# Two layers of a hybrid decoder on one core: norms applied by columns behind the turn, stages opened by block and closed by tile

## Chip, cores and metric
One core of a Trainium2 chip runs the whole kernel in one launch. The time is device microseconds of that core, the median of several executions; lower is better.

## The reference
x has 256 tokens of 1024 channels, in float32. Each of two layers does, with six rows of 1024 numbers (shift, scale, gate, twice) that come from `silu(c) @ w_mod[l] + b_mod[l]`:

```
h = rms_norm(x, norm_mix_g[l]) * (1 + sc1) + sh1
x = x + g1 * hybrid_mixer(h, ...)         # 3 kinds of attention, gates, one output projection
h = rms_norm(x, norm_ffn_g[l]) * (1 + sc2) + sh2
x = x + g2 * f(h)                         # layer 0: dense SwiGLU, D_FF 2816
                                          # layer 1: top 2 of 8 expert SwiGLUs, D_FF 3584
```

`rms_norm(x, g) = x * rsqrt(mean(x*x) + 1e-6) * g`. A last RMSNorm follows. The router picks two of eight experts for each token from `h @ w_router`, with a softmax over the two values picked.

## The kernel before
Every weight passes in units of 128 x 1024 floats (512 KB): SyncE's queue loads one into a ring of six buffers (`raw`), ScalarE copies it rounded (`w_hi`, line 901, 970 in the dense stage), VectorE subtracts for the rest (`w_lo`, lines 1534, 1672), and TensorE multiplies three times, high by high, high by low and low by high (`product`, lines 1123 to 1125). `w_hi` and `w_lo` have three buffers. The units of `w_mod` are not split: VectorE multiplies each by one number of silu(c) per partition and adds it to `mod` (line 1544). `mod` so holds partial sums over 128 partitions; `sum_part` (line 1290) sums a stretch of 512 columns with a product with ones that leaves the row in every partition, and ScalarE copies it (838) or VectorE folds the gain in (1551). Twelve such sums lie among the mixer's operations in layer 0, eight in layer 1, four in the start.

The stages are: start (the first part of w_mod, the first norm), mixer 0, dense stage, mixer 1, routing and experts, the last norm. The order of a mixer's work is written out by `mixer_ops`: projections, twenty attention tasks t (a head pair and a token tile each), merges and the output projection; `Plan` puts the mod units and sums among them, and each engine walks the same list in order. For the tasks t of 0 to 7 GpSimd works out an RMSNorm factor with ten instructions (`rstd`, lines 632 to 638, and a copy, 819) while VectorE's stream waits for it at `norm_out` (1627).

Between stages the norm is made by tokens: ScalarE squares x (847), VectorE does thirteen small steps (`rstd`), then two passes over each 128 x 512 block (1518, 1520); TensorE turns each block (`turn`, 1139), ScalarE rounds it into `ht_hi` (894) and VectorE makes `ht_lo` (1527). Only when all of `ht_lo` is there does the next stage's first product start, a whole unit at a time. The dense stage first clears four PSUM banks with products by zero (1296). The routing (1715 to 1739) works between the last norm and the first gather of an expert's tokens (1400).

## Time and profile before

| | us |
|---|---|
| median of 3 runs | 2026.11 (2024.59 to 2026.83) |
| the profiled execution: its own time | 2026.35 |
| its span in the trace | 2024.6 |
| TensorE busy in the span | 1882.7 (93%) |
| VectorE, ScalarE, GpSimd busy | 1549.8, 1229.3, 108.2 |
| experts (first product to the end of the span) | 1024.3 to 2024.6 |

TensorE's busy time is the largest, so the reader should look for the stretches in which it is idle, and for those in which its granted clock is the lower of its two levels (0.50 in the rows). In the timeline a row gives the start, the time, the engine (with q: its queue issuing a DMA; PEld: a weight load), the line, the tiles and, in brackets, how long the engine had been idle and what released it.

### The profile page before, as it was taken

The page shows a single profiled execution, that of the slowest core. Times are in us where ns is not written, and L with a number is a line of the kernel's source. Part 1 is how long each engine was busy: PE and PEld are TensorE (multiplying, and loading weights), DVE is VectorE, ACT ScalarE, POOL GpSimd, SP SyncE. Part 2 cuts the span into 40 slices and gives each one's busy share as a digit, 9 for nine tenths or more (in the row PEclk, how much of TensorE's full clock was granted, in tenths as well). Part 3 has the DMA queues.
Part 4 walks back from the last instruction along what each step waited for, and adds up shares of the span by engine and source line. Part 5 has one row for each costly group of instructions (what it writes and reads, how often), then busy time and mean ns, then how long its engine had stood idle before and what let it go on. Part 6 is the DMA issues. An engine that isn't in the chain of part 4 may idle for free.

```text
span 2024.6 us, 30586 instructions
## 1 busy us (share of the span) xinstructions
PE 1882.7 (93%) x9934; PEld 1586.2 (78%) x9934; DVE 1549.8 (77%) x1915; ACT 1229.3 (61%) x1548; POOL 108.2 (5%) x189
## 2 busy tenths in 40 slices
PE   2799999989997989998699999999999999999997
PEld 1678987779996779876488888888888888888885
DVE  6765768555556755675779898998989989899998
ACT  1445444445553444444368787787877878788785
POOL 1243000000000430000000000000000000000000
PEclk9899999989997989999889999999999999999999
DMA  7965768446663754674579999998999999999993
GB/s 260 314 197 158 218 194 273 153 147 186 186 203 119 235 161 135 184 230 148 176 250 382 331 379 373 328 382 319 385 347 358 378 326 382 346 359 377 329 379 134
DMA packets 327636, 542.64 MB, mean 268 GB/s; under 512 B 20419, under 2 KB 140025, under 8 KB 327561
## 3 DMA queue, kind: packets, MB, share of 16 engines
q1 hardware_dynamic: 318786, 536.42, 77.1%
q10 hardware_dynamic: 8552, 5.15, 0.9%
q8 instruction: 44, 0.72, 0.1%
q14 instruction: 30, 0.25, 0.0%
q0 software_dynamic: 224, 0.10, 0.0%
HBM read 540.51 MB, written 1.09 MB: 268 GB/s over the span
## 4 chain that ended last, share of the span: by engine, by line
PE 83%; DVE 8%; POOL 3%; issue 2%; DMA 2%; ACT 2%; SPq 0%; DVEq 0%; POOLq 0%; ACTq 0%
PE ps L1123 25%; PE ps L1125 24%; PE ps L1124 24%; PE ps L1400 2%; PE ps L1271 1%; DMA raw<-in_w_mod 1%; DVE w_lo L1534 1%; PE ps L1226 1%; PE ps L1378 1%; PE ps L1290 1%; DVE mod L1544 1%; POOL stat L637 1%; DMA raw<-in_w_in 1%; PE ps L1246 1%; ACT w_hi L901 1%
## 5 line engine op out<-in xcount | busy, mean ns | idle before, releaser
L1747 DVE TENSOR_TENSOR e_lo<-e_raw,e_hi 128x1024 fp32r<-128x1024 f32 x672 | 786.9, 1221 | 33.0 <-ACT e_hi L1009 16.2
L1009 ACT ACTIVATE e_hi<-e_raw 128x1024 fp32r<-128x1024 f32 x672 | 704.6, 1062 | 160.6 <-PE ps L1125 160.5
L1123 PE MATMUL ps<-e_hi,xg_hi 128*128 128x512 f32 x896 | 355.2, 396 | 1.4 <-issue 1.4
L1125 PE MATMUL ps<-e_hi,xg_lo 128*128 128x512 f32 x896 | 350.0, 391 | 0.0
L1124 PE MATMUL ps<-e_lo,xg_hi 128*128 128x512 f32 x896 | 349.7, 390 | 0.0
L1534 DVE TENSOR_TENSOR w_lo<-raw,w_hi 128x1024 fp32r<-128x1024 f32 x184 | 219.6, 1200 | 105.4 <-ACT w_hi L901 101.1
L1123 PE MATMUL ps<-ht_hi,w_hi 128*128 128x256 f32 x864 | 252.0, 292 | 10.1 <-DVE w_lo L1534 10.0
L1124 PE MATMUL ps<-ht_lo,w_hi 128*128 128x256 f32 x864 | 247.5, 286 | 0.0
L1125 PE MATMUL ps<-ht_hi,w_lo 128*128 128x256 f32 x864 | 247.4, 286 | 0.0
L901 ACT ACTIVATE w_hi<-raw 128x1024 fp32r<-128x1024 f32 x184 | 188.6, 1034 | 66.0 <-PE ps L1125 52.5
L1125 PEld LDWEIGHTS ps<-e_hi,xg_lo 128*128 128x128 f32 x896 | 168.7, 188 | 36.3
L1123 PEld LDWEIGHTS ps<-e_hi,xg_hi 128*128 128x128 f32 x896 | 168.9, 188 | 35.0 <-issue 1.6
L1124 PEld LDWEIGHTS ps<-e_lo,xg_hi 128*128 128x128 f32 x896 | 168.9, 189 | 33.4
L1123 PEld LDWEIGHTS ps<-ht_hi,w_hi 128*128 128x128 f32 x864 | 169.0, 196 | 17.3 <-DVE w_lo L1534 11.1
L1123 PE MATMUL ps<-e_hi,he_hi 128*128 128x512 f32 x448 | 174.9, 390 | 1.4 <-DVE he_lo L1752 1.4
L1125 PE MATMUL ps<-e_hi,he_lo 128*128 128x512 f32 x448 | 174.4, 389 | 0.0
L1124 PE MATMUL ps<-e_lo,he_hi 128*128 128x512 f32 x448 | 174.3, 389 | 0.0
L1124 PEld LDWEIGHTS ps<-ht_lo,w_hi 128*128 128x128 f32 x864 | 169.1, 196 | 1.2 <-issue 0.2
L1123 PE MATMUL ps<-w_hi,ht_hi 128*128 128x512 f32 x384 | 162.2, 422 | 7.5 <-DVE w_lo L1534 3.5
L1125 PEld LDWEIGHTS ps<-ht_hi,w_lo 128*128 128x128 f32 x864 | 168.8, 195 | 0.0
L1124 PE MATMUL ps<-w_lo,ht_hi 128*128 128x512 f32 x384 | 154.1, 401 | 0.0
L1125 PE MATMUL ps<-w_hi,ht_lo 128*128 128x512 f32 x384 | 153.6, 400 | 0.0
(226 smaller groups left out, 2358.4 us busy)
## 6 DMA issues: line engine op xcount, KB each, us to landing
e_raw<-in_w_exp_gate SPq DMA_DIRECT2D x224, 512.0 KB, 5.4
e_raw<-in_w_exp_up SPq DMA_DIRECT2D x224, 512.0 KB, 5.9
e_raw<-in_w_exp_down SPq DMA_DIRECT2D x224, 512.0 KB, 5.3
raw<-in_w_in SPq DMA_DIRECT2D x136, 512.0 KB, 5.1
raw<-in_w_mod SPq DMA_DIRECT2D x96, 512.0 KB, 5.1
raw<-in_w_ff_gate SPq DMA_DIRECT2D x22, 512.0 KB, 4.7
raw<-in_w_ff_up SPq DMA_DIRECT2D x22, 512.0 KB, 4.2
raw<-in_w_ff_down SPq DMA_DIRECT2D x22, 512.0 KB, 4.4
```

The costliest lines, as they stand in the source:

```text
L637: step(E.tensor_scalar(t, y, y, a_, ALU.mult, ALU.mult))
L901: A(unit_view(w_hi, u.hl, u), unit_view(raw, u.raw, u), copy).then_inc(high_done, 1)
L1009: A(e_hi[:, hl, :], e_raw[:, slot, :], copy).then_inc(e_high, 1)
L1123: mm(dst, lhs[0], rhs[0], start=start, stop=False)
L1124: mm(dst, lhs[0], rhs[1], start=False, stop=False)
L1125: return mm(dst, lhs[1], rhs[0], start=False, stop=stop)
L1226: last = mm(dst, qkt[rows, pair % 2, m, (NT - 1 - i) * P:(NT - i) * P], qkt[rows, pair % 2, 3 + m, 0:K], start=True, stop=pair < 7)
L1246: last = pe.transpose(flat_scores(half)[:, at_:at_ + P], prob[:, half, m * S + kb * P:m * S + (kb + 1) * P], ident[:])
L1271: last = mm(dst, prob_t[:, half, at_:at_ + P], vals[:, kb, col:col + width], start=s_ == 0, stop=s_ == len(steps) - 1)
L1400: last = mm(ps[:, banks[kb // 4], (kb % 4) * P:(kb % 4 + 1) * P], src[:, i, kb * P:(kb + 1) * P], pick[:, i, :], start=i == 0, stop=i == N ...
L1534: TT(unit_view(w_lo, u.hl, u), unit_view(raw, u.raw, u), unit_view(w_hi, u.hl, u).bitcast(F32), ALU.subtract).then_inc(low_done, 1)
L1747: TT(e_lo[:, k % HE, :], e_raw[:, k % RE, :], e_hi[:, k % HE, :].bitcast(F32), ALU.subtract)\
```

## The change
The mod units of the first part are taken half by half, scale first. Where a norm's scale and shift are wanted, `sum_columns` makes them as columns (channel on the partition), eight products with one column of ones; eight of the twelve row sums of mixer 0 and all four of the start go. x itself is turned, by a product with a diagonal matrix that holds the tokens' norm factors (`turn_x`); ScalarE then scales and shifts each 128-channel block with two per-partition numbers (`norm_high`), rounds it, and VectorE makes the low half (`norm_low`). `first_two` runs the next stage's first two units block by block as the blocks come, and both are split before the norm. The last two units of an output projection, and of the dense stage, are summed token tile by token tile. Squares are taken by halves of 512 columns, x is loaded after the second unit, GpSimd's factor takes eight instructions, the bias loads for the second and third attention kinds go to t = 2 on ScalarE's queue, the gains are loaded as columns on GpSimd's queue, and the routing reads PSUM directly, compares in one instruction and leaves its weights until after the first gather. For the experts the tokens by rows are still needed: GpSimd multiplies x by the scale row and VectorE finishes it (`by_token`).

```diff
+def row_part(l, part, n):
+
+
+    return (part, n) in ((1, 0), (1, 1), (2, 2), (2, 3)) or l == 1 and part > 0
 
...
         self.tasks = self.scores = 0
         start = mod_ops(0, 0, w)
-        self.segment("start", start[:8] + [("gain", None, dict(src="norm_mix_g", l=0))] + start[8:12] +
-                     [("x", None, {})] + start[12:])
+        self.segment("start", start[:2] + [("x", None, {})] + start[2:])
...
+
+        SH2, A2 = mod[:, 0, 0:D], mod[:, 0, D:2 * D]
+
+        SCALES = ((0, 1), (2, 0), (0, 1), (2, 0))
+        SHIFTS = ((0, 0), (1, 1), (0, 0), (1, 1))
+
+        XT = ((2, 3, 4, 5), (2, 3, 4, 5), (6, 7, 4, 5), (2, 3, 4, 5))
+        SUMS = ((6, 7), (6, 7), (6, 5), (6, 7))
...
+        def rstd(step, TS, y, h, t):
+
+
+            step(TS(y.bitcast(I32), h.bitcast(I32), -0.5, float(0x5F3759DF - (1 << 22)), ALU.mult, ALU.add))
+            for _ in range(2):
+                step(TS(t, y, y, h, ALU.mult, ALU.mult))
+                step(TS(y, t, 1.5, y, ALU.subtract, ALU.mult))
+            step(TS(t, y, y, h, ALU.mult, ALU.mult))
+            return TS(y, t, 1.5, y, ALU.subtract, ALU.mult)
...
+                    h, y = stat[:, SS:SS + 1], stat[:, SR:SR + 1]
+                    step(g.tensor_scalar(h, h, 0.5 / (2 * HD), 0.5 * EPS, ALU.mult, ALU.add))
+                    rstd(step, g.tensor_scalar, y, h, stat[:, 26:27]).then_inc(sub_rstd, 1)
+
+            with nc.allow_non_contiguous_dma(reason="gains as columns"):
+                for n, g_ in enumerate((norm_mix_g[0], norm_ffn_g[0], norm_mix_g[1], norm_ffn_g[1])):
+                    pool.dma_start(gcol[:, n, :], g_.rearrange("(kb p) -> p kb", p=P)).then_inc(gcol_landed, 16)
...
+            pool.wait_ge(misc_read, plan.part_ready[1, 2])
+            for i in range(NT):
+                pool.wait_ge(x_ready, 8 + NT + i + 1)
+                for half in range(2):
+                    c_ = slice(half * 512, (half + 1) * 512)
+                    g.tensor_tensor(htok[:, i, c_], x[:, i, c_], A2[:, c_], ALU.mult).then_inc(x_scaled, 1)
+
+            pool.wait_ge(x_ready, 12)
...
+            def norm_high(n):
+
+
+                def rounded(kb):
+                    act.wait_ge(xt_scaled, KB * n + kb + 1)
+                    A(ht_hi[:, kb, :], scaled[:, kb % 4, :], copy).then_inc(hx_high, 1)
+
+                act.wait_ge(col_ready, 2 * n + 2)
+                for kb in range(KB):
+                    act.wait_ge(xt_done, 2 * KB * n + 2 * (kb | 1) + 2)
+                    if kb >= 4:
+                        act.wait_ge(hx_low, KB * n + kb - 3)
+                    at_ = (kb % 2) * S
+                    A(scaled[:, kb % 4, :], ps[:, XT[n][kb // 2], at_:at_ + S], ACT.Identity,
+                      bias=mcol[:, n, 1, kb:kb + 1], scale=mcol[:, n, 0, kb:kb + 1]).then_inc(xt_scaled, 1)
+                    if kb:
+                        rounded(kb - 1)
+                rounded(KB - 1)
...
+            def bias_of_b_and_c():
+
                 r = 2 * A_HEADS
-                act.dma_start(bias[:, r + gr:r + G * B_HEADS:G, :], toeplitz(r + gr * B_HEADS, B_HEADS))\
-                    .then_inc(bias_landed, 16)
-            act.dma_start(bias[:, N_BIAS:N_BIAS + 1, :], toeplitz(N_BIAS, 1)).then_inc(bias_landed, 16)
+                for gr in range(G):
+                    act.dma_start(bias[:, r + gr:r + G * B_HEADS:G, :], toeplitz(r + gr * B_HEADS, B_HEADS))\
+                        .then_inc(bias_late, 16)
+                act.dma_start(bias[:, N_BIAS:N_BIAS + 1, :], toeplitz(N_BIAS, 1)).then_inc(bias_late, 16)
...
                         pair, i = tasks[a["t"]]
+                        if (l, a["t"]) == (0, 2):
+                            bias_of_b_and_c()
...
                     elif kind == "turn_merged":
-                        turn_high(1 + 3 * l, 0.5)
+                        turn_high(l, 0.5)
+                    elif kind == "out" and a["n"] == 1 and a["k0"] == 2:
+                        for i in range(NT):
+                            act.wait_ge(x_ready, 8 * l + i + 1)
+                            squares(i, 0, hh if l else None)
+
+                for i in range(NT):
+                    if l == 0:
+                        dense_high(i)
+                    act.wait_ge(x_ready, 8 * l + NT + i + 1)
+                    squares(i, 1, hh if l else None)
...
+                opening = plan.segments["mix1"][0]
+                high(opening[0])
+                for i in range(NT):
+                    for half in range(2):
+                        act.wait_ge(x_ready, 4 + 2 * i + half + 1)
+                        squares(i, half)
+                        if (i, half) == (0, 0):
+                            high(opening[1])
...
+                if n == 0:
+                    act.wait_ge(units_done, plan.split_n)
+                    act.wait_ge(low_done, plan.split_n)
+                    unit(0, 0, 0)
+                    unit(0, 0, 1)
+                    norm_high(3)
+                    act.wait_ge(router_raw, 1)
+                    A(ft[:], ps[0:NE, 7, 0:S], copy).then_inc(router_copied, 1)
+                    for i in range(NT):
+                        act.wait_ge(h_ready, 2 * i + 2)
+                        A(hh[:, i, :], htok[:, i, :], copy).then_inc(hh_done, 1)
+                for j in range(2 * (n == 0), 5):
                     unit(0, 0, j)
                 gathered(e0 + 1)
+                if n == 0:
+                    act.wait_ge(route_exp_in, 1)
+                    A(route[:, 0, :, 1:2], route[:, 0, :, 0:1], ACT.Exp).then_inc(route_exp, 1)
...
+            def sum_columns(n, j):
+
+
+                part, half = (SCALES, SHIFTS)[j][n]
+                if n == 0:
+                    pe.wait_ge(mod_used, 8 * (j + 1))
+                else:
+                    pe.wait_ge(mod_used, 16 * (3 * (n // 2) + part + 1))
+                if SUMS[n][j] == 7:
+                    pe.wait_ge(misc_read, plan.last_misc["start" if n == 0 else f"mix{n // 2}"])
+                for kb in range(KB):
+                    c0 = half * D + kb * P
+                    last = mm(ps[:, SUMS[n][j], j * KB + kb:j * KB + kb + 1], mod[:, part, c0:c0 + P], ones[:, 0:1],
+                              start=True, stop=True)
+                last.then_inc(col_sums, 1)
+
+            def turn_x(n):
+
+
+                pe.wait_ge(diag_made, NT * (n + 1))
+                for kb in range(KB):
+                    for j in range(2):
+                        if XT[n][kb // 2] == SUMS[n][j]:
+                            pe.wait_ge(col_ready, 2 * n + 1 + j)
+                    for i in range(NT):
+                        at_ = (kb % 2) * S + i * P
+                        mm(ps[:, XT[n][kb // 2], at_:at_ + P], x[:, i, kb * P:(kb + 1) * P], diag[:, i, :],
+                           start=True, stop=True).then_inc(xt_done, 1)
...
+            def first_two(n, banks, weights):
+
+
+                for kb in range(KB):
+                    pe.wait_ge(hx_low, KB * n + kb + 1)
+                    for bank, (wh, wl) in zip(banks, weights):
+                        last = product(ps[:, bank, 0:S], (wh[:, kb, :], wl[:, kb, :]),
+                                       (ht_hi[:, kb, :], ht_lo[:, kb, :]), kb == 0, kb == KB - 1)
+                        if kb == KB - 1:
+                            last.then_inc(units_done, 1)
...
+                        if kind == "out" and a["n"] == 1 and a["k0"] >= KB - 4:
+
+                            closing.append((a["k0"], wh, wl))
+                            for i in range(NT * (len(closing) == 2)):
+                                tok = slice(i * P, (i + 1) * P)
+                                for k0, ch, cl in closing:
+                                    for k in range(nk):
+                                        last = product(ps[:, i, 0:width],
+                                                       (hi[:, k0 + k, tok], lo[:, k0 + k, tok]),
+                                                       (ch[:, k, :], cl[:, k, :]), False, k0 + k == KB - 1)
+                                    if i:
+                                        last.then_inc(units_done, 1)
+                                if i == 0:
+                                    last.then_inc(tile0_done, 1)
+                            continue
                         for i in range(NT):
                             if kind == "out" and a["n"] == 0 and a["first"]:
...
+                def last_downs(k):
+
+
+                    for j in range(2):
+                        pe.wait_ge(low_done, dense_slots(k + j)[3] + 1)
+                    for i in range(NT):
+                        tok = slice(i * P, (i + 1) * P)
+                        for j in range(2):
+                            pe.wait_ge(d_low, FB - 1 + j)
+                            hl = dense_slots(k + j)[1]
+                            for n in range(2):
+                                cols = slice(n * 512, (n + 1) * 512)
+                                last = product(ps[:, 2 * i + n, :], (act_hi[:, j, tok], act_lo[:, j, tok]),
+                                               (w_hi[:, hl, cols], w_lo[:, hl, cols]), False, j == 1)
+                                if j == 1 and not (i and n):
+                                    last.then_inc(d_tile0, 1)
+                            if i and j == 0:
+                                last.then_inc(units_done, 1)
+                    last.then_inc(units_done, 1)
+
...
-                down(k + 2, FB - 2)
-                down(k + 3, FB - 1, stop=True)
+                pe.wait_ge(d_prod, FB - 1)
+                sum_columns(2, 0)
...
+            def norm_factors(n):
+
+
+                y, h, t = [stat[:, c:c + NT] for c in (RS, SQ, TMP)]
+                dve.wait_ge(sq_done, 4 * n + 4)
+                step(STT(h, h, 0.5 * EPS, stat[:, SQ + NT:SQ + 2 * NT], ALU.add, ALU.add))
+                newton(y, h, t)
-                    norm_factor(n)
+                    dve.wait_ge(xt_done, 2 * KB * n)
+                else:
                 for i in range(NT):
+                    TS(diag[:, i, :], ident[:], stat[:, RS + i:RS + i + 1], None, ALU.mult).then_inc(diag_made, 1)
...
+            def scales(n):
+                dve.wait_ge(gcol_landed, 16 * 2 * DEPTH)
+                dve.wait_ge(col_sums, 2 * n + 1)
+                STT(mcol[:, n, 0, :], ps[:, SUMS[n][0], 0:KB], 1.0, gcol[:, n, :], ALU.add, ALU.mult).then_inc(col_ready, 1)
+
+            def shifts(n):
+                dve.wait_ge(col_sums, 2 * n + 2)
+                V.tensor_copy(mcol[:, n, 1, :], ps[:, SUMS[n][1], KB:2 * KB]).then_inc(col_ready, 1)
+
+            def by_token(i, half):
+
+
+                c_ = slice(half * 512, (half + 1) * 512)
+                dve.wait_ge(x_scaled, 2 * i + half + 1)
+                STT(htok[:, i, c_], htok[:, i, c_], stat[:, RS + i:RS + i + 1], SH2[:, c_], ALU.mult, ALU.add)\
+                    .then_inc(h_ready, 1)
+
+            def norm_low(n):
+
+
+                for kb in range(KB):
+                    if n == 3 and kb in (2, 4, 6):
+                        by_token((kb - 2) // 4, (kb // 2 - 1) % 2)
+                    dve.wait_ge(hx_high, KB * n + kb + 1)
+                    TT(ht_lo[:, kb, :], scaled[:, kb % 4, :], ht_hi[:, kb, :].bitcast(F32), ALU.subtract)\
+                        .then_inc(hx_low, 1)
...
                     elif kind == "turn_merged":
-                        turn_low(1 + 3 * l, 0.5)
+                        turn_low(l, 0.5)
+                        scales(2 * l + 1)
                     elif kind == "out" and a["last"]:
+                        if l == 0 and a["n"] == 1:
+                            dense_low(0)
...
+                scales(2)
+                use(plan.segments["mix1"][0][0])
+                dve.wait_ge(misc_read, plan.part_ready[0, 2])
                 for i in range(NT):
-                    if i == 0:
-                        dve.wait_ge(d_tile0, 1)
-                    else:
-                        dve.wait_ge(units_done, dense_split0 + 3 * FB)
                     for n in range(2):
+                        if i and n:
+                            dve.wait_ge(units_done, dense_split0 + 3 * FB)
+                        else:
+                            dve.wait_ge(d_tile0, 2 * i + n + 1)
                         cols = slice(n * 512, (n + 1) * 512)
                         step(TT(upd[:], ps[:, 2 * i + n, :], G2[:, cols], ALU.mult))
...
-                dve.wait_ge(e_consts, 4)
-                L = route[:, 5]
-                step(V.tensor_copy(L, ps[:, 7, 0:NT * NE].rearrange("p (i e) -> p i e", i=NT)))
+                logits = [ps[:, 7, NE * i:NE * (i + 1)] for i in range(NT)]
                 for i in range(NT):
-                    step(V.max(top_v[:, i, :], L[:, i, :]))
-                    step(V.max_index(top_i[:, i, :], top_v[:, i, :], L[:, i, :]))
+                    step(V.max(top_v[:, i, :], logits[i]))
+                    step(V.max_index(top_i[:, i, :], top_v[:, i, :], logits[i]))
+                dve.wait_ge(e_consts, 3)
                 step(V.tensor_copy(top_f[:], top_i[:]))
+                step(TT(route[:, 1:3], iota_s[:, 0, 0:NE].unsqueeze(1).unsqueeze(1).broadcast_to([P, 2, NT, NE]),
+                        top_f[:, :, 0:2].rearrange("p i j -> p j i").unsqueeze(3).broadcast_to([P, 2, NT, NE]),
+                        ALU.is_equal))
+                TT(table[:, 1, :, 1:NE + 1], route[:, 1], route[:, 2], ALU.add).then_inc(member_done, 1)
...
+            for u in units[12:]:
+                use(u)
+            opening = plan.segments["mix0"][0]
+            use(opening[0])
+            shifts(0)
+            use(opening[1])
+            norm_low(0)
             small_parameters()
             mixer(0)
```

## Rows read from the trace of the kernel before

**Rows 1.** Windows: length; busy PE, PEld, DVE, ACT, POOL; clock, DMA share, GB/s.
```profile
0.00:58.30 58.30, 12.07 (x26) 5.40 (x26) 37.61 (x60) 10.14 (x17) 11.15 (x21) 0.89 0.82 267
411.00:426.00 15.00, 5.93 (x23) 3.75 (x22) 12.90 (x30) 5.59 (x11) 0.00 (x0) 0.62 0.03 3
616.00:635.00 19.00, 5.79 (x22) 3.62 (x20) 16.63 (x33) 6.39 (x10) 4.73 (x4) 0.59 0.06 24
987.00:1024.20 37.20, 19.52 (x88) 15.25 (x86) 26.56 (x64) 13.76 (x18) 2.43 (x4) 0.60 0.23 71
```

**Rows 2.** Waits of TensorE: releaser, us in total, times, longest.
```profile
PE ps L1290 <- DVE mod L1544: 28.1, 1, 28.1
PE ps L1280 <- DVE o_tok L1627: 14.6, 7, 4.0
```

**Rows 3.** Timeline, start: start us, us, what, [idle before <- releaser].
```profile
31.86 5.46 DVE L1544 SCALAR_TENSOR_TENSOR mod<-raw,cs,mod 128x1024 f32<-128x1024 f32 x4 [2.55 <-DMA raw<-in_w_mod]
44.80 8.45 SPq L698 DMA_DIRECT2D raw<-in_w_in  x4
58.34 0.58 PE L1123 MATMUL ps<-ht_hi,w_hi 128*128 128x256 f32 x1 [7.10 <-DVE w_lo L1534]
66.52 0.40 PE L1123 MATMUL ps<-w_hi,ht_hi 128*128 128x512 f32 x1
```

**Rows 4.** DMA issues: size, median us to landing.
```profile
cond<-in_c ACTq DMA_DIRECT2D x1, 4.0 KB, 2.3
```

**Rows 5.** Groups by form: shapes, count, busy us, mean ns, idle before.
```profile
L919 ACT ACTIVATE qkt<-ps 128x256 f32<-128x256 f32 x64 | 24.4, 382 | 70.5 <-PE ps L1125 70.5
L948 ACT ACTIVATE prob<-prob,stat 128x256 f32<-128x256 f32 x28 | 14.0, 502 | 26.1 <-DVE stat L1585 26.1
L1684 DVE TENSOR_TENSOR act_lo<-act_t,act_hi 128x256 fp32r<-128x256 f32 x22 | 9.2, 420 | 0.5 <-ACT act_hi L982 0.5
```

**Rows 6.** Chain that ended last, one gather of the experts: start us, us.
```profile
1139.11 3.53 PE ps L1400 x32
```

**Rows 7.** Timeline, a row sum in the first mixer.
```profile
351.82 1.10 PE L1290 MATMUL ps<-mod,ones 128*128 128x512 f32 x2 [0.31 <-DVE ot_lo L1632]
```

**Rows 8.** Timeline, GpSimd's norm factors and TensorE behind them.
```profile
95.13 1.15 POOL L634 TENSOR_SCALAR stat<-stat 128x1 f32<-128x1 f32 x1
100.65 0.18 POOL L819 COPY stat<-stat 128x1 f32<-128x1 f32 x1
101.36 0.45 PE L1280 MATMUL ps<-ident,o_tok 128*128 128x128 f32 x1 [4.02 <-DVE o_tok L1627]
```

**Rows 9.** Timeline, ScalarE's queue issuing bias loads.
```profile
41.69 3.71 ACTq L885 DMA_DIRECT2D bias<-bias_rows  x3
```

**Rows 10.** Timeline between the first mixer and the dense stage.
```profile
413.99 1.06 ACT L847 ACTIVATE merged<-x 128x1024 f32<-128x1024 f32 x1 [0.30 <-DVE x L1659]
419.18 1.11 PE L1139 MATMUL ps<-ident,merged 128*128 128x128 f32 x4 [6.84 <-DVE merged L1520]
435.50 0.42 DVE L1680 TENSOR_TENSOR act_t<-silu_g,ps 128x256 f32<-128x256 f32 x1 [4.61 <-PE ps L1125]
```

**Rows 11.** Timeline between the dense stage and the second mixer.
```profile
621.78 1.06 ACT L847 ACTIVATE merged<-x 128x1024 f32<-128x1024 f32 x1 [1.75 <-DVE x L1703]
627.38 1.12 PE L1139 MATMUL ps<-ident,merged 128*128 128x128 f32 x4 [10.06 <-DVE merged L1520]
643.94 0.40 PE L1123 MATMUL ps<-w_hi,ht_hi 128*128 128x512 f32 x1
```

**Rows 12.** Timeline between the second mixer and the experts.
```profile
994.59 1.11 PE L1139 MATMUL ps<-ident,merged 128*128 128x128 f32 x4 [6.81 <-DVE merged L1520]
1011.99 0.17 DVE L1732 COPY route<-table 128x16 f32<-128x16 f32 x1
1015.78 3.65 PE L1400 MATMUL ps<-pick,hh 128*128 128x128 f32 x16 [1.26 <-DVE pick L1763]
```

**Rows 13.** Groups by form: table loads in the dense loop.
```profile
L970 ACT ACT_TABLE_LOAD x10 | 12.8, 1283 | 0.2
```

404 lines of the change are left out of this document (189 added, 215 removed).

## Prediction
> **What bounds the kernel now.** I read the stages first, then who made TensorE wait, then the timeline of each seam. The windows [rows 1] show TensorE busy for only 12.07 of the first 58.30 us, 5.93 of 15.00 between mixer 0 and the dense stage, 5.79 of 19.00 between the dense stage and mixer 1, and 19.52 of 37.20 ahead of the experts, at a granted clock of 0.60 there. That is 86 us of idle time in four places, and a good part of what runs in them runs at the lower clock. The waits say the same by releaser: 28.1 us once on the partial sums of `mod`, and 14.6 us in seven pieces on the attention output behind GpSimd's factor [rows 2]. In the expert stage no row of waits is left but one of issue, so a microsecond taken from a seam should be a microsecond of the whole. I therefore work out when each seam ends in the new order, and take the rest of the time as it is. Four windows, mixer 0 and mixer 1 are touched; the tail behind the experts is not.
>
> **The start: 66.5 to 51.5, 15 us.** Before, mod units end at 31.86 + 5.46 = 37.3, the first w_in loads are issued only at 44.80 (behind the gain load, which waits for the row sums), the first product runs at 58.34 and the value units begin at 66.52 [rows 3]. In the new order nothing stands between the mod and the w_in loads, so both opening units land behind the last mod unit, at about 37.5: the four last mod units took 5.46 us on VectorE [rows 3], 1.37 each, and loads keep about that pace. Taken off is one 512 KB gain load (1.3 us by that pace). Added are four loads of 1024 elements of 4 bytes. One such load, `cond`, landed in 2.3 us with everything before it idle [rows 4], so each may cost the stream nothing or up to 1 us; I take 1.5 for the four (0 to 4). Last mod done: 37.3 − 1.3 + 1.5, near 37; since the vector for the bias no longer sits among the last four, 36 to 37, I take 36.3. Eight column products follow. Each is two instructions with 128-column weights; a gather has 32 instructions of that kind in 3.53 us at the upper clock [rows 6], 0.11 each, and 16 in 3.65 us at the lower [rows 12], 0.23 each. TensorE has been idle, so 16 x 0.23 = 3.7: 40.0. The other eight sums and `turn_x` lie earlier, beside the mod loads. ScalarE then does a block in one scaled instruction (0.50, the nearest row has 256 columns and a per-partition number) and one rounding (0.38), less about 0.1 that each overlaps [rows 5]: 0.8 a block, VectorE's 0.42 beside it. TensorE takes six products of 256 columns a block: before, the 48 products of such a pair ran from 58.34 to 66.5, 8.2 us with a part at the lower clock [rows 3]. First block ready 41.7, so 41.7 + 8.0 = 49.7. The third unit is not split ahead: ScalarE does the small parameters and a table load of 1.28 [rows 13], then its copy, VectorE its subtraction, about 2 us after TensorE is ready: 51.5. Ends: 18 if loads keep up, 10 if the small elements delay them and the third unit's split comes late. The Trainium skill ("DMA: Bandwidth & Descriptors", Rules for kernel authors) says that a non-contiguous last dimension becomes one descriptor for each element, and speaks so against these column loads. By its measured floor of about 10.5 ns a packet (section Bandwidth) 4096 over 16 engines are an estimate of 2.7 us; the sum above with that would be 1.2 us smaller.
>
> **Mixer 0: sums gone, 8 us.** One row sum is two instructions, 1.10 us with some overlap at its end, and some of them have a small wait beside them [rows 7]. Eight go: 8 x 0.9 = 7.2, and 0.8 of waits. In that stage TensorE is what ends it, so I count all of it (6.9 to 8.9). The columns of `sum_columns(1, 0)` come while TensorE waits for `ht_low` at the turn of the merge: nothing, and 1.8 (16 x 0.11) if that cover is gone.
>
> **Bias loads at t = 2: 2 us lost.** Four DMA issues stand ahead of task 2's exponential on ScalarE. Three of them took 3.71 us of its queue [rows 9], say 5 for four. Queued behind are the exponential, then `w_hi` of the next units; TensorE has one or two units split, 3 to 5 us of work. So 2 us, between 0 and 5. Their 2.5 MB then share the DMA engines with the weights, which the start is relieved of.
>
> **GpSimd's factor in both mixers: 7 us.** Ten instructions become eight: the product by −0.5 (1.15) and the copy (0.18) go [rows 8], 1.5 with their gaps. TensorE waited seven times, 14.6 us in all, the longest 4.02 [rows 2, 8]. Each wait shrinks by the smaller of 1.5 and itself, which is 9 us at most; some of it VectorE's queue behind the wait gives back, so 6, and 1 for the clock, since a wait of 4.02 is followed by products at the lower level. Ends: 2 and 12.
>
> **Mixer 0 to dense: 5 us.** TensorE ended at 419.18 − 6.84 = 412.34 [rows 10]. x is complete at 413.99 as before: the last tile's two VectorE steps still follow the last product. The squares are half as wide (−0.4), the steps of the factor about the same, and one diagonal (0.3 each, two of them) replaces two passes over 512 columns (about 0.7 each, by 0.42 for 256 [rows 5]): the first turn starts near 417.8 in place of 419.18. Sixteen products of x of two instructions each are 32 x 0.215 = 6.9 us at the lower clock, 3.5 at the upper. The chip's clock rises in some such stretches and not in others: the gather of rows 12 is at the lower all along, the pair of units in rows 3 came out of it. I take 5.9 for the turn, 423.7. The products by zero are gone. ScalarE's 0.8 a block and TensorE's 1.7 a pair of blocks keep pace, so the last block is ready at 425.6, before TensorE wants it. 48 products at the upper clock are 5.7 (the lower would be 10): 429.5. Before, the same point is the end of VectorE's wait at 435.50 [rows 10]. That is 6; I take 5, since part of the pair may run slow. If the clock stays low through the whole turn: turn end 424.7, the pair 7.8, gain 3. Ends 3 and 6.5. The weights: both opening units are split beside the norm (cover 412 to 417), and each would cost 2.3 if it came behind, as in the kernel before.
>
> **Dense to mixer 1: 6.5 us.** TensorE ended at 627.38 − 10.06 = 617.32, the last squares began at 621.78, the value units at 643.94 [rows 11]. `sum_columns(2, 0)` ahead of the last two units puts 1.8 on TensorE (16 x 0.11), less 0.4 for a split that is no longer late. But the first PSUM bank is complete three quarters of the two units ahead of the end, so VectorE's eight passes of 0.7 begin at about 615.0 and end at 620.8, 0.9 earlier; squares half as wide 0.4, diagonal 0.8: first turn at 624.5 (before 627.4). Then 6.1 for the turn and 5.8 for the pair: 636.4, a gain of 7.5; I take 6.5, ends 4.5 and 8.
>
> **Mixer 1 to experts: 6 us.** TensorE ended at 994.59 − 6.81 = 987.78, the member table was there at 1011.99 + 0.17, the gather began at 1015.78 [rows 12]. New: first turn at 993.2, its end at 999.3 to 1000.1; the last block is ready at 1002, the router's 24 products finish at 1002.5 (1005.2 at the lower clock); copy and turn 1.1; member table 1.6 behind (two maxima, two indices, a cast, a comparison and a sum, at about 0.2 each) where it took about 5; ten small products 2.3; VectorE's three steps and two picks 1.2: gather at 1009 to 1011.5. GpSimd's four products of x by the scale row are new to this trace; between 0.7 (VectorE's time for 512) and 3 us each they lie in the 987 to 999 that the norm takes anyway. I take 6, ends 4.2 and 7.2. The gather and the cold products behind it stay.
>
> **Sum.** 15 + 8 − 2 + 7 + 5 + 6.5 + 6 = 45.5 us. From the profiled execution's own 2026.35 that is 1980.9; the median of the runs shown is 0.24 lower and its spread 2.2, so it makes no difference. The bounds add up to 60.6 and 25.6, 1966 and 2001.
>
> **Rivals.** *The clock stays low through every turn.* For it: the gather's 0.23 an instruction from start to end [rows 12]. Against: the pair of rows 3 left it within its 8.2 us. It costs 2 to 3 us at each of three seams: 1989. *The first mixer gives the start back.* DMA share in the start is already 0.82 [rows 1], and 3.5 MB of bias must still come; if the weights' ring runs dry where the bias loads are, 10 us of the start's 15 are lost: 1991. For it, the third unit's and later loads; against, the ring's six buffers and the earlier begin. *Slower than before: table loads in the norm.* Per block ScalarE now alternates Identity (scale and shift as columns) and Copy. In the dense loop each load of a table takes 1.283 and there are ten at one line alone, where two kinds of function alternate [rows 13]. If Identity and Copy needed different tables it would be two loads a block, 16 a norm, 64 in four norms: 82 us, so 2026.35 − 45.5 + 82 = 2063. It decides from 36 loads on, more than one in every two instructions. Against it: Copy needed no load between exponentials and tanh in the mixers. The Trainium skill ("ScalarE: Activation LUTs", Table sets: the hidden batching unit) has identity and copy in every table set; by that rule none of the 64 comes and the sum stands.
>
> **Numbers.** Forecast 1980.9 with 0.66, its own range 1972 to 1989; low clock 0.14; given back 0.12; table loads 0.04; 0.04 for a mishap I don't name, half slower. The range of 8 in 10 is 1968 to 1996: all of the forecast, nearly all of the two milder rivals. A measurement of this kernel can tell 0.2%, 4 us. Slower by more than that: 0.05; within: 0.02; faster: 0.93.
>
> **What would show it.** Start: SyncE issues w_in before 30, value units begin at 50 to 53; if later, see whether DMA or the column sums released ScalarE's first block. Mixer 0: four row sums (eight instructions) in it, no wait above 2.6 behind GpSimd. Seams: idle plus turn 11 us from the last product to the first of the pair, and at most one table load in a norm. Routing: the member table within 2 us of the first maximum, the gather 21 to 24 us behind mixer 1's last product (before 28.0). The forecast is wrong if the first mixer takes over 340 us from its value units to its end, or if ScalarE shows more than 4 table loads in the norms.

## The result and the profile after

The changed kernel takes 1999.66 us (median of 4 runs, 1999.11 to 2001.92), the kernel before 2025.35 in the same comparison: a ratio of 0.9876, with a 95% interval of 0.9863 to 0.989. It is faster by 25.7 us where 45.5 were forecast, and it lies outside the range of 1968 to 1996. The profiled execution took 2001.92, its span is 2000.0 (before 2024.6).

Read by stages, from one TensorE mark to the next in both traces, in us:

| stretch | before | after | gain | forecast |
|---|---|---|---|---|
| start to the value units | 66.52 | 52.68 | 13.8 | 15 |
| value units to mixer 0's last product | 345.8 | 353.2 | −7.4 | 9.5 |
| from there to the dense stage's first unit ready | 23.1 | 17.2 | 5.9 | 5 |
| from there to mixer 1's first scores | 218.8 | 213.7 | 5.1 | 6.5 |
| mixer 1, to its last product | 333.5 | 329.1 | 4.4 | 3.5 |
| from there to the gather | 28.0 | 25.2 | 2.8 | 6 |

(The 9.5 of mixer 0 is 8 for the sums, less 2 for the bias loads, and half of GpSimd's 7.) The experts behind the gather take 1008.8 us before and 1008.9 after. So the start and two of the seams (the stretches between two stages) came, the last seam by half, and 17 of the 21 us that are missing are missing in one stage: mixer 0 became longer, though eight row sums of TensorE's had left it.

These are the windows of the changed kernel that answer to [rows 1]: the opening up to the first product (44 us now, 58 before) and the three seams, in the same columns:

```profile
0.00:44.04 44.04, 12.06 (x67) 10.64 (x67) 27.80 (x36) 8.09 (x17) 12.41 (x23) 0.89 0.93 303
405.90:420.90 15.00, 11.60 (x79) 11.52 (x80) 8.41 (x27) 8.61 (x22) 0.00 (x0) 0.77 0.17 47
609.60:628.60 19.00, 14.02 (x93) 13.34 (x94) 11.43 (x27) 10.53 (x23) 4.72 (x4) 0.82 0.20 57
965.70:999.60 33.90, 21.37 (x118) 19.25 (x117) 22.30 (x50) 16.19 (x29) 6.75 (x8) 0.65 0.15 47
```

TensorE is now busy for 11.60 of the 15.00 us at the end of mixer 0, where it had 5.93. Mixer 0 as one window, first the kernel before, from 66.5 to 412.3:

```profile
66.50:412.30 345.80, 327.24 (x1912) 274.24 (x1910) 232.46 (x378) 153.89 (x277) 46.79 (x80) 0.98 0.68 210
```

and the changed kernel, with the waits of TensorE in that window (releaser, us in total, times, longest) and the row in which the longest wait ends:

```profile
52.70:405.90 353.20, 327.15 (x1913) 277.18 (x1913) 232.99 (x377) 154.86 (x281) 39.89 (x64) 0.96 0.68 211
...
PE ps L1411 <- DVE o_tok L1821: 9.4, 3, 3.8
PE ps L1198 <- DVE w_lo L1723: 4.7, 6, 1.5
PE ps L1411 <- DVE o_tok L1816: 4.3, 1, 4.3
PE ps L1402 <- issue: 3.3, 3, 2.0
...
348.36 0.45 PE L1411 MATMUL ps<-ident,o_tok 128*128 128x128 f32 x1 [4.35 <-DVE o_tok L1816]
```

TensorE's idle time in the stage grew from 18.6 to 26.0 us. Its busy time stayed at 327, though eight row sums of about 0.9 us had left and only sixteen short column products had come (1.8 us by the forecast's price): what was left ran slower, at a granted clock of 0.96 after 0.98. A wait of 4.35 us that the kernel before did not have stands ahead of the turn of task 19's output (`o_tok`, L1816). VectorE's timeline says why:

```profile
336.00 2.48 DVE L1733 SCALAR_TENSOR_TENSOR mod<-raw,cs,mod 128x1024 f32<-128x1024 f32 x2
338.39 1.22 DVE L1723 TENSOR_TENSOR w_lo<-raw,w_hi 128x1024 fp32r<-128x1024 f32 x1
...
342.75 1.22 DVE L1723 TENSOR_TENSOR w_lo<-raw,w_hi 128x1024 fp32r<-128x1024 f32 x1
343.89 1.28 DVE L1733 SCALAR_TENSOR_TENSOR mod<-raw,cs,mod 128x1024 f32<-128x1024 f32 x1
345.09 0.28 DVE L1826 TENSOR_TENSOR ot_lo<-ps,ot_hi 128x128 fp32r<-128x128 f32 x1
345.29 1.21 DVE L1723 TENSOR_TENSOR w_lo<-raw,w_hi 128x1024 fp32r<-128x1024 f32 x1
346.42 1.28 DVE L1733 SCALAR_TENSOR_TENSOR mod<-raw,cs,mod 128x1024 f32<-128x1024 f32 x1
347.62 0.60 DVE L1816 TENSOR_SCALAR o_tok<-ps,stat 128x64 f32<-128x64 f32 x2
...
338.00:348.00 10.00, 4.86 (x25) 3.52 (x24) 9.83 (x14) 1.96 (x3) 0.00 (x0) 1.00 0.84 276
```

In the 10 us before the turn VectorE is busy for 9.83 and TensorE for 4.86. Its 0.6 us for the output stand behind two `mod` instructions and two splits.

The mod units are there because of the row sums that are not. `mixer_ops` spreads one list, mod units and row sums together, over the slots of the mixer. With the list shorter by nine entries and the slots the same, 46 of the 48 mod units moved: from task 17's scores to the end stood 11 mod units and 4 row sums before, and 14 mod units after. A row sum is work of TensorE; a mod unit is 1.28 us of VectorE. The last mod unit of the mixer ends at 346 before and at 352.5 after, though the stage began 14 us earlier.

### The profile page after: what moved, and what is told of

Its sections match the earlier page's. It is cut to its first block, busy times and chain, and to the rows that moved or that the text cites. A ratio compares the mean times of both kernels' runs of the same rounds, so it can differ in the third digit from the quotient of the medians.

```text
span 2000.0 us, 30976 instructions
## 1 busy us (share of the span) xinstructions
PE 1884.7 (94%) x10098; PEld 1604.0 (80%) x10098; DVE 1533.5 (77%) x1905; ACT 1242.6 (62%) x1607; POOL 105.3 (5%) x165
## 4 chain that ended last, share of the span: by engine, by line
PE 84%; DVE 7%; issue 3%; POOL 2%; ACT 2%; DMA 1%; ACTq 0%; SPq 0%; DVEq 0%
PE ps L1198 25%; PE ps L1200 24%; PE ps L1199 24%; PE ps L1552 2%; DVE mod L1733 1%; PE ps L1402 1%; PE ps L1357 1%; PE ps L1529 1%; DVE w_lo L1723 1%; DMA raw<-in_w_mod 1%; POOL stat L667 1%; PE ps L1239 1%; PE ps L1377 1%; ACT w_hi L962 1%; DVE merged L1842 1%
```

## The experiments

All times are medians; the kernel before took 2024.7 to 2026.0 in these comparisons.

**The places of the mod units.** The removed entries stay in the list as empty places.

```
-    todo = [o for (ml, part) in mods for o in mod_ops(ml, part, w)]
+    todo += ops_[:16] + [sums_.get(n, None) for n in range(4)]
+    todo.insert(len(todo) - 8, None)
...
-            woven += todo[done:upto]
+            woven += [o for o in todo[done:upto] if o is not None]
```

> The changed kernel, with nine empty places in the list of what is woven into mixer 0: where the kernel before had its eight row sums and its gain load, nothing is issued, and the 48 mod units stand again where they stood before. Theory W (the places of the mod units are what mixer 0 lost; those of tasks 17 to 19 and of the last gates make VectorE late for task 19's output): the idle time of 4.35 us in front of the last turn_out goes below 1, the clock no longer falls there, the end of the mixer comes 5 to 8 us earlier, the whole is 1992 to 1995. Theory C (the row sums were cover, and taking them out opens a wait of the same length wherever the units stand): the end of mixer 0 moves by less than 1.5 us, the whole is 1998 to 2001.

Measured: 1990.99 us (0.9836, 0.982 to 0.9853), 8.7 faster than the changed kernel with not one instruction more or less. The whole mixer and the wait at its end, in the profile of this run:

```profile
53.20:393.80 340.60, 321.92 (x1913) 273.11 (x1913) 232.38 (x377) 155.75 (x282) 40.37 (x64) 0.97 0.71 219
...
337.69 0.30 PE L1418 MATMUL ps<-ident,o_tok 128*128 128x128 f32 x1 [1.99 <-DVE o_tok L1823]
```

The stage takes 340.6 in place of 353.2. Of the 12.6 us, 7.3 are idle time (26.0 to 18.7) and 5.2 are busy time of the same 1913 instructions, that is, clock. About two of the 12.6 belong to the execution: in the profile of e5 below, where mixer 0 is the changed kernel's, the stage takes 350.9. The wait went from 4.35 to 1.99, not below 1 as expected: VectorE still has a split and other steps ahead of task 19's output. The waits behind the norm steps of tasks 0 to 7 fell too, from 9.4 to 6.3 us. That the places cost most of what is missing is shown, since nothing else differs (theory W against theory C); how much of it each wait caused is not.

**The sums themselves.** On top of that, eight idle sums.

```
+    [sums_.get(n, ("idle_sum", None, dict(part=..., l=..., n=n))) for n in range(4)]
...
+                    elif kind == "idle_sum":
+                        act.wait_ge(mod_mm, a["nth"] + 1)
+                        A(ps[:, 7, :], ps[:, 7, :], copy).then_inc(misc_read, 1)
```

> As e1, but in eight of the nine places TensorE again does a row sum (its result is not used) and ScalarE again takes 128x512 out of the bank. Theory W says that the sums themselves cost what the forecast said, 8 x 0.9 = 7.2 us on top of e1 in mixer 0, so that this kernel stands near the changed one, 1998 to 2003. Theory C: the sums cost less than 3 us on top of e1, since TensorE has to wait there anyway.

Measured: 2002.09 us, 11 more than e1 (its runs go from 1998.3 to 2004.2); in the profiles mixer 0 ended 9.9 us later. The forecast's 8 us for the eight sums was right, if a little low. They were taken back in the same stage by where the rest then stood.

With the sums and the old places both there, mixer 0 takes 350.2 us (53.5 to 403.7), 4.4 more than in the kernel before, where the forecast had it 1.5 shorter. So these 6 us are missing for another reason than the places: the bias loads cost 3.2 in place of 2, and the 3.5 of GpSimd's factor did not come, as told below; the rest is of the size by which executions differ.

**The bias loads.** They go from ScalarE's queue to SyncE's, at task 2's place.

```
-                        if (l, a["t"]) == (0, 2):
-                            bias_of_b_and_c()
...
+                    if (name, kind, a.get("t")) == ("mix0", "scores", 2):
+                        sp.wait_ge(bias_rows, 16)
+                        for gr in range(G + 1):
...
+                            sp.dma_start(to, ...).then_inc(bias_late, 16)
```

> The changed kernel, with the four bias loads of branches B and C issued by SyncE, at task 2's place in the order of its weight loads, in place of ScalarE ahead of task 2's exponential. If ScalarE's queue is what they cost (5.6 us of issue in front of the exponential), 3 us come back between the scores of task 2 and of task 3 and stay to the end of mixer 0: 1996 to 1997.5. If their 2.5 MB on the DMA engines are the cost, nothing comes back, or the weights of tasks 3 to 5 are late instead: 1999 to 2002.

Measured: 2000.3 us, no difference. By the scores of each task in the two profiles it is 3.7 us behind the changed kernel at task 2, 2.9 ahead at task 4, and 3.3 ahead from task 9 to task 19; mixer 0's last product is only 0.2 earlier. Two stretches of its tail, with the clock in the third column from the end:

```profile
345.00:360.00 15.00, 14.80 (x54) 12.01 (x55) 5.99 (x8) 5.65 (x8) 0.00 (x0) 0.80 0.59 181
...
380.00:393.00 13.00, 13.00 (x60) 10.87 (x60) 6.16 (x9) 4.80 (x6) 0.00 (x0) 0.87 0.41 128
```

The wait of 4.38 us for `o_tok` stayed, and behind it these stretches were granted 0.80 and 0.87: 15 x 0.20 + 13 x 0.13 = 4.7 us, where the changed kernel lost 1.7 after its wait (12 us at 0.86). That is 3.0 more, and it is where the lead was lost. How large the lead was is less sure: in e5's profile, where these loads stand on ScalarE's queue as well, the scores of tasks 9 and 19 come 1.7 us earlier than in the changed kernel's. So the loads cost between 1.7 and 3.3 us at their place on ScalarE. On SyncE's queue they brought a new wait: ScalarE waited 8.5 us for the load of a weight, and TensorE 5.1 us behind it.

**GpSimd's factor, made by VectorE.** The eight steps run on VectorE, at the place of the norm step (L1821).

```
-            sub_norms(0)
...
+                        step(TS(h, h, 0.5 / (2 * HD), 0.5 * EPS, ALU.mult, ALU.add))
+                        rstd(step, TS, y, h, stat[:, 26:27]).then_inc(sub_rstd, 1)
                         dve.wait_ge(sub_rstd, 8 * l + a["t"] + 1)
```

> The changed kernel, with the eight steps of the factor of tasks 0 to 7 done by VectorE ahead of its own norm step, in both mixers, and none of them by GpSimd. Theory L (a step of GpSimd of 128x1 cannot run while VectorE works on two operands in SBUF, so its chain waits for two to four of VectorE's 1.2 us instructions whatever its own count): on VectorE the eight steps take about 1.6 us in all, the waits of TensorE for o_tok behind them (9.4 us in mixer 0, 6.4 in mixer 1) fall to under 4 in sum, and VectorE has room for 2 x 8 x 1.6 = 26 us (it is busy 0.66 of these stretches): 8 to 12 us faster, 1988 to 1992. Rival (count): the time is the number of steps, GpSimd has them in parallel to VectorE's queue, and taking them in line costs VectorE 1.6 us a task: 0 to 8 us slower, 2000 to 2008.

Measured: 2001.82 us (1997.7 to 2003.6), in the rival's range, with executions too far apart to tell it from no change. The eight steps took 2.0 us in all, but the wait is no shorter, 11.3 us in mixer 0 and 7.6 in mixer 1, where the changed kernel has 9.4 and 6.4. VectorE in that run, from the sum of squares to the norm step:

```profile
77.70 1.22 DVE L1721 TENSOR_TENSOR w_lo<-raw,w_hi 128x1024 fp32r<-128x1024 f32 x1
78.84 2.48 DVE L1731 SCALAR_TENSOR_TENSOR mod<-raw,cs,mod 128x1024 f32<-128x1024 f32 x2
81.23 1.22 DVE L1721 TENSOR_TENSOR w_lo<-raw,w_hi 128x1024 fp32r<-128x1024 f32 x1
82.36 1.28 DVE L1731 SCALAR_TENSOR_TENSOR mod<-raw,cs,mod 128x1024 f32<-128x1024 f32 x1
83.56 0.15 DVE L1820 TENSOR_SCALAR stat<-stat 128x1 f32<-128x1 f32 x1
...
85.61 0.35 DVE L1823 SCALAR_TENSOR_TENSOR o_tok<-o_tok,stat,subg 128x128 f32<-128x128 f32 x1
```

Nearly six of the eight us are VectorE's own queue. The next experiment follows from it: the steps and the norm right behind the sum of squares, ahead of the queue.

```
                             V.tensor_tensor_reduce(...).then_inc(sub_sum, 1)
+                            step(TS(h, h, ...)); rstd(step, TS, y, h, ...)
+                            STT(o, o, y, subg[:, l, :], ALU.mult, ALU.mult).then_inc(o_normed, 1)
```

> The changed kernel, with the factor of tasks 0 to 7 made by VectorE as soon as it has the sum of squares, and the norm step right behind it, ahead of the w_lo and mod instructions that stood between (in e4_factor_vector the same steps stood behind them). Theory Q (what TensorE waits for is VectorE's own queue: three to five instructions of 1.2 us between the sum of squares and the norm step, whoever makes the factor): the waits for o_tok of tasks 0 to 7, 15.8 us over both mixers, go below 3; w_lo comes 2 us later eight times a mixer and costs TensorE 2 to 4 us of it again; 8 to 12 us faster, 1988 to 1992. Rival: w_lo takes the place of o_tok as what TensorE waits for, and the waits for w_lo grow by 10 us or more: 1997 to 2003.

Measured: 2004.52 us, 5 slower than the changed kernel. The waits for `o_tok` of tasks 0 to 7 are gone, and this stands in their place, in mixer 0 and in mixer 1:

```profile
PE ps L1196 <- DVE w_lo L1721: 11.3, 9, 3.8
...
PE ps L1196 <- DVE w_lo L1721: 11.8, 9, 3.7
```

Theory Q names the queue rightly and its remedy wrongly: putting one of VectorE's results first makes the next one late. The rival's mechanism came, at a little more than its price. The two mixers differ in it. In mixer 0 the waits for `o_tok` and `w_lo` were 9.4 and 4.7 us and became 11.3 for `w_lo` alone, and the stage took 351.0 us, no longer than in the changed kernel (353.2) or in e5 (350.9). In mixer 1 they were 6.4 and 2.2 and became 11.8, and the stage took 333.3 us in place of 329.1: there the loss lies.

**The last seam.** GpSimd's four products wait for the norm's diagonals.

```
-                pool.wait_ge(x_ready, 8 + NT + i + 1)
+                pool.wait_ge(diag_made, 4 * NT)
```

> The changed kernel, with GpSimd's four products of x by the scale row (and its small constants behind them) started only when VectorE has made the diagonals of the last norm, in place of as soon as a tile of x is complete. Theory L (a VectorE instruction that reads and writes SBUF twice over and a GpSimd instruction shut each other out): the update of x of 1.24 us and the first step of the factor of 1.88 us in this seam fall to about 0.7 and 0.2, the diagonals come 2 to 2.5 us earlier, the gather begins 1.5 to 2.5 us earlier: 1997.5 to 1998.5. Rival (these two instructions are slow for a cause of their own, or the products now delay VectorE's low parts by as much): the gather moves by less than 0.5 us: 1999 to 2000.5.

Measured: 1996.75 us, 2.9 faster. The changed kernel, VectorE and GpSimd between 964 and 972:

```profile
964.91 2.55 POOL L861 TENSOR_TENSOR merged<-x,mod 128x512 f32<-128x512 f32 x2 [224.12 <-DVE x L1856]
966.78 1.23 DVE L1856 TENSOR_TENSOR x<-x,lifted 128x512 f32<-128x512 f32 x1
968.09 2.55 POOL L861 TENSOR_TENSOR merged<-x,mod 128x512 f32<-128x512 f32 x2 [0.63 <-DVE x L1856]
969.44 1.86 DVE L1678 TENSOR_SCALAR stat<-stat 128x2 int32<-128x2 int32 x1
```

and the same instructions in this run:

```profile
965.01 0.69 DVE L1856 TENSOR_TENSOR x<-x,lifted 128x512 f32<-128x512 f32 x1
966.75 0.17 DVE L1678 TENSOR_SCALAR stat<-stat 128x2 int32<-128x2 int32 x1
969.36 5.22 POOL L861 TENSOR_TENSOR merged<-x,mod 128x512 f32<-128x512 f32 x4 [230.33 <-DVE diag L1673]
```

1.23 fell to 0.69 and 1.86 to 0.17: 2.2 us. The first turn begins 5.25 us behind the column sums in place of 7.86, and the gather comes 2.7 nearer to them. Theory L holds for these. (The profiled execution gained 4.8 us; most of the rest is mixer 0, where no instruction differs.)

**Together.** e7 has old places, bias loads on SyncE, and the late products; e8 has the early factor as well.

> The changes of e1_old_places, e3_bias_sync and e5_pool_late together. The bias loads alone brought 3.3 us up to task 19, and the full queue of VectorE behind task 19 took them back; with the mod units in their old places there is room there. If that is so, their 3 us stay: 1991.0 minus 3 minus 1.5 to 2 from the last seam, 1986 to 1987. If the 3.3 us are lost again without the crowding, it is something else behind the first mixer that takes them: 1989 to 1991.

Measured: 1985.75 us (0.9804, 0.9787 to 0.982), 5.2 below e1 and in the range of the first theory. The profile does not bear its mechanism out. Mixer 0 of this run:

```profile
51.70:392.40 340.70, 322.05 (x1913) 273.88 (x1913) 232.53 (x377) 155.46 (x282) 42.40 (x64) 0.97 0.70 219
```

It takes 340.7 us, where e1 took 340.6: the bias loads' 3 us did not stay in it, as a new wait of 4.8 came with them, told below. Of the 6.2 us between the two profiled executions 2.8 are the last seam and 1.5 the start, which is the same in both kernels; the remaining 2 are spread over the stages behind.

> e7_places_bias_pool with e6_factor_first. By theory Q the o_tok waits that are left in it (about 12 us over both mixers) go, half of it given back to w_lo: 1977 to 1982. By the rival no gain over e7: 1985 to 1990.

Measured: 1991.14 us, 5.4 slower than e7. The rival's sign, and a little more than its price; it is the same loss as e6 against the changed kernel, and in the profiles it lies in mixer 1 again (336.4 us in place of 329.1; mixer 0 took 339.8 in place of 340.7).

In e7 the weight behind the bias loads landed late. ScalarE's row and TensorE's:

```profile
85.61 1.06 ACT L977 ACTIVATE w_hi<-raw 128x1024 fp32r<-128x1024 f32 x1 [8.26 <-DMA raw<-in_w_in]
...
86.99 1.22 PE L1415 MATMUL ps<-vals,prob_t 128*128 128x128 f32 x4 [4.81 <-ACT prob_t L1029]
```

So e9 issues them at task 5's place: `-("mix0", "scores", 2)`, `+("mix0", "scores", 5)`.

> e7_places_bias_pool, with SyncE issuing the four bias loads at task 5's place in place of task 2's. In e7 the weights behind them landed late: ScalarE waited 8.26 us for a w_in load and TensorE 4.8 us at 86.99. If that wait is the bias loads' bytes ahead of weights that are due, it goes where the ring is full again: 3 to 4 us faster than e7, 1981.5 to 1983. If the bytes cost as much wherever they stand, the wait only moves to tasks 3 to 6: 1985 to 1987.

Measured: 1984.8 us, 1 us under e7 and within what can be told from it. The wait of 4.8 is gone and mixer 0 ended 2.9 us earlier:

```profile
52.20:389.60 337.40, 321.45 (x1913) 273.74 (x1914) 232.52 (x378) 155.82 (x282) 44.27 (x64) 0.97 0.71 221
```

In these two profiles, then, the place of the loads is worth 3.4 us of mixer 0 (337.3 in place of 340.7): they stand where the weights behind them are not yet due. All but 0.2 of it was lost again in mixer 1, which is the same in both, between the scores of tasks 5 and 6. In this execution that stretch had a wait of 2.77 and then this clock:

```profile
678.00:691.00 13.00, 12.98 (x76) 10.89 (x72) 6.54 (x17) 6.44 (x13) 2.27 (x8) 0.79 0.49 140
```

13 x 0.21 is 2.7 us; in e7 the same tasks were granted 1.00, behind a wait of 1.99.

**Units away from both ends.** The slots get a weight of 2 up to task 7, 4 up to task 16, and none from 17 on.

```
+        spare.append(n * (2 if task < 8 else 4 if task < 17 else 0))
```

> e9_bias_later with a place for the mod units of its own in both mixers in place of the old one: half as dense up to task 7 as from task 8 to 16, and none from task 17 on. Theory W2 (a mod unit costs TensorE nothing where VectorE is not what a task waits for; it costs where it stands ahead of a norm step of tasks 0 to 7, or of the outputs of tasks 18 and 19): the waits for o_tok of tasks 0 to 7 fall from about 10 us over both mixers to under 6 and the 2.0 of task 19 goes: 4 to 7 us faster than e9, 1976 to 1979. Rival: with up to two units more in each of tasks 11 to 16, w_lo or the ring's loads are late there: no faster than e9.

Measured: 1983.88 us, as e9. By task 12 it is 1.3 us behind e9, by task 14 9.1; the emptier tail wins about half of that back (4.2 behind at mixer 1's first scores), and mixer 1 the rest. One stretch of this run shows the price of the crowding, a wait of 2.3 us in it and the clock at 0.77:

```profile
225.00:240.00 15.00, 12.72 (x57) 10.00 (x56) 10.66 (x14) 5.93 (x11) 0.00 (x0) 0.77 0.97 285
```

The waits that theory W2 was to remove are still there: those for `o_tok` of tasks 0 to 7 are 11.8 us over both mixers (e9 13.1), where under 6 were expected, and one of 1.7 stands at the end of each mixer. So the theory that a mod unit costs nothing away from those outputs did not hold, and of the two orders that were tried beside the changed kernel's neither is better than the other.

**The column loads.** One execution, without the four loads of gains as columns (all gains are 1, so the results differ, a second round of experts runs, and the whole takes 3004.98 us; only the start is read).

> The changed kernel, without the four loads of the norms' gains as columns (each of 1024 elements of 4 bytes); 128x8 constants are written in their place, so the gains are all 1 here. If the small elements delay the mod loads, the last mod unit ends 1 to 2.5 us before the 38.2 us of the changed kernel and the first product comes as much earlier than 44.04. If they cost the stream nothing, both stand within 0.5 us of it.

TensorE's column sums and first product, in the changed kernel:

```profile
38.30 3.57 PE L1225 MATMUL ps<-ones,mod 128*128 128x1 f32 x16 [7.38 <-DVE mod L1733]
44.04 0.55 PE L1198 MATMUL ps<-ht_hi,w_hi 128*128 128x256 f32 x1 [2.17 <-DVE ht_lo L1708]
```

and in this run:

```profile
36.14 3.57 PE L1225 MATMUL ps<-ones,mod 128*128 128x1 f32 x16 [5.72 <-DVE mod L1733]
41.88 0.55 PE L1198 MATMUL ps<-ht_hi,w_hi 128*128 128x256 f32 x1 [2.17 <-DVE ht_lo L1708]
```

Both stand 2.16 us earlier. But the start varies by itself: in the ten other runs with the same start, e1 to e10, the column sums begin between 37.15 (e4) and 39.12 (e2). Against these 36.14 is 1 to 3 us early, and that is as closely as the price of 4096 small elements beside the mod loads is known.

> e9_bias_later, with the columns of the three later gains loaded behind the column sums of the first norm (about 30 us) in place of before them; only the first gain's 1024 small elements stand among the mod loads. In e11_no_columns, without all four, the last mod unit ended at 36.1 in place of 38.2. If that is a price per element, three of four parts of it come back: last mod unit done at 36.6, the start 1.6 us earlier, 1983.2. If the small elements only move to where the w_in loads are due, the first products are as late as before and the time is e9's, 1984.8.

Its diff moves three of the four loads behind `pool.wait_ge(col_sums, 2)`. Measured: 1984.21 us (1979.27 to 1984.42; 0.9785, 0.9772 to 0.9799). The column sums begin at 36.25 (e9: 37.88), the 1.6 us expected, but the first product at 42.57 (e9: 43.62), 1.05 earlier: ScalarE's first block of the norm now stands behind its copy of the second opening unit, which begins when its load has landed (39.69), and no longer behind the column sums. 36.25 is below all eleven starts with the loads in front. The end of mixer 0 and the gather stand 1.0 us earlier than in e9. It has the lowest ratio of all, 15 us under the changed kernel and 42 under the kernel before; from e9 and e10 the timing alone does not tell it apart.

## Why the prediction was wrong

**Start, 15: right within its bounds.** 13.8; the small elements took 1 to 3 us where 1.5 stood (e11). The last mod unit came at 38.2, not 36.3; from there to the value units it was 14.4 us, where 15.2 were forecast.

**Mixer 0, 8 for the sums: the step that failed.** The term itself is right (e2: 10 to 11). What failed is the sentence that TensorE ends the stage, "so I count all of it". It took the other work's places as given, at a cost of nothing, while the same edit that drops the sums moves 46 VectorE instructions of 1.28 us. The old order and the new rule were at hand, and the new order was not written down. e1 puts the price of the move at 8.7 us in the median and 12.6 in the profiled mixer. That is most of what is missing. The forecast's own sign of being wrong, a first mixer of over 340 us, came: it took 353.2. (It took 345.8 before, so the forecast asked of it to fall below 340.)

**Bias loads, −2:** 3.2 between the scores of tasks 2 and 3, inside its range; which share of it reaches the end depends on what stands behind (in e3 and e7 none of mixer 0; in e9 3.4 us of mixer 0, lost again in mixer 1).

**GpSimd's factor, 7: wrong in its mechanism.** The forecast counted instructions. The changed kernel, GpSimd's chain of task 0 and what VectorE did beside it:

```profile
78.88 1.22 DVE L1723 TENSOR_TENSOR w_lo<-raw,w_hi 128x1024 fp32r<-128x1024 f32 x1
79.06 1.09 POOL L837 TENSOR_SCALAR stat<-stat 128x1 f32<-128x1 f32 x1 [32.73 <-DVE stat L1811]
80.02 2.47 DVE L1733 SCALAR_TENSOR_TENSOR mod<-raw,cs,mod 128x1024 f32<-128x1024 f32 x2
80.24 1.10 POOL L665 TENSOR_SCALAR stat<-stat 128x1 int32<-128x1 int32 x1
81.45 2.31 POOL L667 TENSOR_SCALAR stat<-stat 128x1 f32<-128x1 f32 x1
...
85.12 0.33 POOL L667 TENSOR_SCALAR stat<-stat 128x1 f32<-128x1 f32 x1
```

The same instruction takes 0.33 us when VectorE is idle and 2.31 when it is not: each of the first three ends within 0.2 us of the end of a VectorE instruction (80.10, 81.3, 83.6). The 1.15 us that the dropped product cost [rows 8] was such a wait, and the next instruction in line took it over: from the sum of squares to the norm step task 0 took 8.2 us before and 7.8 now, and 7.8 in e4 with no GpSimd in it. TensorE's waits for `o_tok` of tasks 0 to 7 were 14.6 us in seven [rows 2] and have not become less:

```profile
PE ps L1411 <- DVE o_tok L1821: 15.7, 6, 3.8
```

The longest is 3.8 us, where the prediction named a wait above 2.6 behind GpSimd as a sign against it. Mixer 1's 4.4 us, near the 3.5 of the forecast, are no confirmation: its `o_tok` waits fell by 1.1, and the rest fits the clock, which was at 0.87, 0.94 and 0.80 in three stretches of 13 us of tasks 2 to 6 before and at 0.86 in one of 12 us after (5.1 us against 1.7). That was read, not tried.

The Trainium skill ("SBUF — State Buffer", SBUF: two separate sides) has VectorE and GpSimd share a pair of ports that the first to start holds for its whole instruction, where VectorE reads two SBUF tensors or runs in a two-port mode. These rows and e5's agree in that the two engines held each other up. For e5's 0.17 us step that took 1.86 and reads a single tensor the rule asks for the two-port mode, and no run here shows in which mode it ran. That rule would have priced the factor by the number of VectorE instructions in the way. e4 shows that this is not the whole: with no GpSimd in the chain, VectorE's queue was as late by itself.

**Seams.** Mixer 0 to dense 5.9 for 5, dense to mixer 1 5.1 for 6.5: right within their bounds. The three turns took 6.34, 5.38 and 6.58 us, for 5.9 and 6.1 in the forecast. To the experts, 2.8 for 6, below its range, with the gather 25.2 us behind mixer 1's last product where 21 to 24 were named: the forecast said that GpSimd's products "lie in the 987 to 999 that the norm takes anyway". They lay there and held up VectorE's norm, 2.2 us by rows and 2.7 by e5. The member table stood 1.6 us behind the first maximum, as said.

**Rivals.** No table load came in a norm. The turns stayed under the 6.9 us of the low clock throughout. The second rival, that mixer 0 gives the start back, named the right stage, with 10 us where about 17 were lost, and the wrong mechanism: weights were no later in the changed kernel than before (in mixer 0 ScalarE waited 5.8 us for loads of w_in, 6.7 before). e7 shows what that would have looked like. That its stage was the right one was luck.

## What to carry to other kernels

Where a list is spread over slots by its length, an entry taken out moves nearly all the others: write the new order down and count, engine by engine, what stands ahead of each result that is due. A saving on one engine is kept only where the others leave room, and 10 us in which one engine is busy for 9.8 are the place to look. Price an instruction on GpSimd by what VectorE does beside it, and the other way round.

## What the runs showed of the hardware

Longer waits and a lower granted clock went together, so that the move of the mod units cost twice: the same 1913 instructions of mixer 0 took 321.9 us of TensorE with 18.7 us idle (e1), and 327.2 with 26.0 idle. But the clock also fell where no wait of note stood near (0.87 in e3's 380 to 393), and executions of one kernel spread by up to 6 us (e4), so differences of 2 us between these kernels cannot be told by the medians. A stage of a profile is no sure measure of them either: mixer 0 of the same instructions took 353.2 and 350.9 us in two profiles, and the same start put its column sums between 37.15 and 39.12. What lowers the clock where no wait stands stays open.
